# Ten chunks of a gated feed-forward as seven block products in place of eight

## The edit

Chunk 0 stays. For chunks 1 to 10 the product of the chunk's 512x1024 transposed weights and the 1024x1024 transposed activations is cut into 2x2 blocks (gate and up by the halves of the inner size; those halves by the halves of the tokens) and formed with seven block products, in Winograd's form of Strassen's method. The four sums of activation blocks are made once, by VectorE and GpSimd, and split into high and low parts; the four sums of weight blocks are made for each chunk by VectorE, from the raw weights, before ScalarE and GpSimd split them. One block product is 24 matmuls on half the inner size into two PSUM banks, and the eight banks hold four block products. VectorE adds the products up; `first_kept` and `second_kept` are buffers in SBUF. Split factors sit in six slots of the two weight buffers. Loads of x4, of the last gain and of the first hidden rows are put later, since their buffers hold the sums.

```diff
-TAIL_PLAN = (("mk", 2, 4), ("mv", 2, 2), ("outa", 2, 8), ("outb", 2, 8), ("out2", 2, 8), ("mq", 2, 8), ("mo", 2, 8), ("ffu", 11, 8))
+TAIL_PLAN = (("mk", 2, 4), ("mv", 2, 2), ("outa", 2, 8), ("outb", 2, 8), ("out2", 2, 8), ("mq", 2, 8), ("mo", 2, 8), ("ffu", 1, 8))
...
+    WINO = FF // (2 * P) - 1
...
+        moving = ((x_of(xT_hi, 0, 0), x_of(xT_lo, 0, 0)), (x_of(xT_hi, 1, 0), x_of(xT_lo, 1, 0)), t2, t3, t4, t1,
+                  (x_of(xT_hi, 1, 1), x_of(xT_lo, 1, 1)))
...
+        factor = (quarter(0), quarter(1), quarter(0), quarter(2), quarter(3), sum_raw, quarter(1))
...
+        def all_read(eng, s, i):
+            m, place = divmod(s, 7)
+            eng.wait_ge((p1_kept, gate_set, sum_kept, sum_kept, hid_set, up_set, gate_set)[place],
+                        (2, 4, 6, 6, 4, 4, 4)[place] * m + (0, 0, 0, 2, 0, 2, 2)[place] + i + 1)
...
+                def low_factor(s):
+                    pool.wait_ge(w_hi_set, SPLIT + s + 1)
+                    pool.tensor_tensor(slot_of(w_lo, s), factor[s % 7], slot_of(w_hi, s).bitcast(F32), ALU.subtract).then_inc(w_split, 1)
...
+                def factors(m, which):
+                    if which == 0:
+                        for q in (2, 3):
+                            dve.wait_ge(w_in[q], quarter_in(m))
+                        if m:
+                            dve.wait_ge(w_split, SPLIT + 7 * (m - 1) + 6)
+                        dve.tensor_tensor(sum_raw, quarter(2), quarter(3), ALU.add).then_inc(w_sum, 1)
...
+                def x_sums_first():
...
+                    ch.link(dve.tensor_tensor(t1_raw, f32(r12[0]), f32(r11[0]), ALU.subtract))
+                    dve.wait_ge(x_diff, 1)
+                    ch.link(dve.tensor_tensor(t1_raw, t1_raw, t2_raw, ALU.add))
+                    ch.link(dve.tensor_tensor(t2_raw, f32(r22[0]), t1_raw, ALU.subtract))
+                    dve.tensor_tensor(t2_raw, t2_raw, f32(r22[1]), ALU.add).then_inc(x_sum, 1)
...
+                    ch.link(dve.tensor_tensor(t4_raw, f32(r21[0]), t2_raw, ALU.subtract))
+                    low_sum(t2, 1, t2_raw)
+
+                def x_sums_last():
+                    dve.wait_ge(x_diff, 2)
+                    ch.link(dve.tensor_tensor(t3_raw[:], f32(r22[0]), f32(r12[0]), ALU.subtract))
+                    dve.tensor_tensor(t3_raw[:], t3_raw[:], t3_rest[:], ALU.add).then_inc(x_sum, 1)
+                    dve.tensor_tensor(t4_raw, t4_raw, f32(r21[1]), ALU.add).then_inc(x_sum, 1)
+                    low_sum(t3, 2, t3_raw[:])
+                    low_sum(t4, 3, t4_raw)
+                    low_sum(t1, 4, t1_raw)
...
+                        dve.tensor_tensor(rows[:, slot], bank_of(7 * m + 1, i), first_kept(i), ALU.add).then_inc(gate_set, 1)
...
+                        dve.tensor_tensor(second_kept(i), bank_of(7 * m + 2, i), first_kept(i), ALU.add).then_inc(sum_kept, 1)
...
+                x_sums_last()
+                for m in range(WINO):
+                    gate_first(m)
+                    sums_second(m)
+                    if m + 1 < WINO:
+                        for which in range(3):
+                            factors(m + 1, which)
+                    sums_third(m)
+                    hidden_first(m)
+                    if m + 1 < WINO:
+                        factors(m + 1, 3)
+                    up_second(m)
+                    gate_second(m)
+                    hidden_second(m)
+                for i in range(4):
+                    low_hidden(i)
...
                 pe.wait_ge(x_lo, TURNS)
+                for m in range(WINO):
+                    for place in range(7):
+                        s = 7 * m + place
+                        pe.wait_ge(w_split, SPLIT + s + 1)
+                        if m == 0 and 2 <= place < 6:
+                            pe.wait_ge(x_lo, TURNS + place - 1)
+                        xx_hi, xx_lo = moving[place]
+                        ww_hi, ww_lo = slot_of(w_hi, s), slot_of(w_lo, s)
+                        if s == 2:
+                            all_taken(pe, GROUPS)
+                        for i in range(2):
+                            if s >= 4:
+                                all_read(pe, s - 4, i)
+                            for k in range(4):
+                                for part, (xx, ww) in enumerate(((xx_hi, ww_hi), (xx_lo, ww_hi), (xx_hi, ww_lo))):
+                                    ins = pe.matmul(bank_of(s, i), ww[:, k, i * P:(i + 1) * P], xx[:, k],
+                                                    start=(k == 0 and part == 0), stop=(k == 3 and part == 2))
+                            ins.then_inc(mm_done, 1)
```

More of the change, by code:

```diff
@@ L88, in sb, with over @@
     def sb(self, name, shape, dt=F32):
-        return self.ctx.enter_context(self.nc.sbuf_tensor(f"{self.name}_{name}", list(shape), dt))
+        tensor = self.ctx.enter_context(self.nc.sbuf_tensor(f"{self.name}_{name}", list(shape), dt))
+        self.place[name] = self.nc.sbuf_base - 4 * int(np.prod(shape[1:]))
+        return tensor
+    def over(self, name, shape, dt, under, skip):
+        return self.nc.alloc_sbuf_tensor_at(f"{self.name}_{name}", list(shape), dt, offset=self.place[under] + 4 * skip)
     def ps(self, name, shape, dt=F32):
@@ L3167, in loads_of, with quarter_in, down_in @@
         c, q = divmod(piece, 4)
-        return 16 * (c + 1) if c < 14 else 224 + 32 * (c - 13) if c < CHUNKS else 576 + 16 * (c - CHUNKS + 1)
+        return 16 * (c + 1) if c < CHUNKS - 1 else 16 * (CHUNKS + 1)
+    def quarter_in(m):
+        return 16 * (CHUNKS + 2 + m)
+    def down_in(i):
+        return 16 * (CHUNKS + 2 + WINO + i // 4)
     with Stage(nc, name) as st:
@@ L3191, in query, with slot_of, down_slot, hidden_row @@
             return rows[:, 2 * k + h] if k < 4 else xn[:, k - 4, h * BANK:(h + 1) * BANK]
+        x_of = lambda x, kh, half: x[:, 4 * kh:4 * kh + 4, half * BANK:(half + 1) * BANK]
+        four = lambda v: v.rearrange("p a (b n) -> p (a b) n", n=BANK)
+        t1_hi, t1_lo = (st.over(f"t1_{n}", [P, 4, BANK], F32R, "xn", at) for n, at in (("hi", 0), ("lo", 2 * D)))
+        t2_hi, t2_lo = (st.over(f"t2_{n}", [P, 4, BANK], F32R, "ring", at) for n, at in (("hi", 0), ("lo", 2 * D)))
+        t3_raw, t3_rest = (st.over(n, [P, 4, BANK], F32, under, 12 * BANK) for n, under in (("t3_raw", "w_lo"), ("t3_rest", "w_hi")))
+        t1_raw, t2_raw = four(xn[:, 2:4]), four(ring[:, 2:4])
+        t1, t2, t3 = (t1_hi[:], t1_lo[:]), (t2_hi[:], t2_lo[:]), tuple(w[:, 1, 4:8] for w in (w_hi, w_lo))
+        t4 = (x_of(xT_hi, 0, 1), x_of(xT_lo, 0, 1))
+        moving = ((x_of(xT_hi, 0, 0), x_of(xT_lo, 0, 0)), (x_of(xT_hi, 1, 0), x_of(xT_lo, 1, 0)), t2, t3, t4, t1,
+                  (x_of(xT_hi, 1, 1), x_of(xT_lo, 1, 1)))
+        t4_raw = four(gains[:])
+        quarter = lambda q: w_raw[:, 2 * q:2 * q + 2].rearrange("p a (b n) -> p (a b) n", n=2 * P)
+        sum_raw = scratch[:].rearrange("p a b -> p (a b)")[:, 0:2 * BANK].rearrange("p (k n) -> p k n", n=2 * P)
+        factor = (quarter(0), quarter(1), quarter(0), quarter(2), quarter(3), sum_raw, quarter(1))
+        first_kept = lambda i: gains[:, 0, i * BANK:(i + 1) * BANK]
+        second_kept = lambda i: gains[:, 1, i * BANK:(i + 1) * BANK]
+        def slot_of(w, s):
+            at = (4, 5, 0, 1, 2, 3)[s % 6]
+            return w[:, at // 4, 2 * (at % 4):2 * (at % 4) + 2].rearrange("p a (b n) -> p (a b) n", n=2 * P)
+        def down_slot(w, i):
+            at = (i + 2) % 8
+            return w[:, at // 4, 2 * (at % 4):2 * (at % 4) + 2]
+        def hidden_row(m, half, i):
+            return (m + 1) % 2 * 4 + 2 * half + i
         p_ = scratch[:].rearrange("p a b -> p (a b)")[:, 0:4 * MEM].rearrange("p (u m) -> p u m", m=MEM)
@@ L3210, in closing_layers @@
         out_stored, x4_in = st.sems_of("out_stored", 4), st.sems_of("x4_in", 4)
+        x_diff, x_sum, w_sum, p1_kept, sum_kept, gate_set, silu_set, up_set, hid_set = (
+            st.sem(s) for s in ("x_diff", "x_sum", "w_sum", "p1_kept", "sum_kept", "gate_set", "silu_set", "up_set", "hid_set"))
         def taken(eng, G):
@@ L3246, in load_piece, with load_quarter, load_down @@
                         sp.dma_start(w_raw[:, 2 * q:2 * q + 2, j * wid:(j + 1) * wid], src).then_inc(w_in[q], 16)
+                def load_quarter(m, q):
+                    if m == 0:
+                        sp.wait_ge(w_split, SPLIT - 3 + q)
+                    else:
+                        sp.wait_ge(w_split, SPLIT + 7 * (m - 1) + (7, 7, 4, 6)[q])
+                    at = q // 2 * FF + (m + 1) * 2 * P
+                    src = a["w_ffn_in_2"][q % 2 * BANK:(q % 2 + 1) * BANK, at:at + 2 * P].rearrange("(k p) n -> p k n", p=P)
+                    sp.dma_start(quarter(q), src).then_inc(w_in[q], 16)
+                def load_down(i):
+                    q, k = i % 4, i % KB
+                    if i < 4:
+                        sp.wait_ge(w_split, SPLIT + 7 * (WINO - 1) + (7, 7, 4, 6)[q])
+                    else:
```

(198 more changed lines are left out.)

66 lines of the change are left out of this document (48 added, 18 removed).

## The program it belongs to

```python
def _swiglu(h, w_in, w_out):
    gate, up = jnp.split(h @ w_in, 2, axis=-1)
    return (jax.nn.silu(gate) * up) @ w_out
...
        h = _rms_norm(x, ffn_pre_norm[l])
        x = x + _rms_norm(_swiglu(h, w_ffn_in[l], w_ffn_out[l]), ffn_post_norm[l])
```

## Where the time went without the edit

| | before |
|---|---|
| median of 3 runs | 4275.52 us (4272.73 to 4277.03) |
| span of the profiled execution | 4275.4 us |
| TensorE busy | 3876.2 us (91%), 20807 matmuls |
| VectorE busy | 1981.0 us (46%) |
| ScalarE busy | 1928.9 us (45%) |
| GpSimd busy | 1048.2 us (25%) |
| share of line 3819 (TensorE) in the chain of work that ended last | 22% |
| share of line 3837 (TensorE) in it | 6% |

### Profiler output for the unedited kernel

How to read it: one execution, slowest core, us unless ns; L and a number is a source line. 1 busy time by engine, 2 the same in 40 slices (tenths; PEclk the granted TensorE clock), 3 DMA queues, 4 the chain that set the end, 5 groups by cost and what they waited for, 6 DMA issues and landing times. The chain is left out here.

```text
span 4275.4 us, 55107 instructions
## 1 busy us (share of the span) xinstructions
PE 3876.2 (91%) x20807; PEld 3254.4 (76%) x20807; DVE 1981.0 (46%) x3625; ACT 1928.9 (45%) x3433; POOL 1048.2 (25%) x660
## 2 busy tenths in 40 slices
PE   8989998969968999998688865997999999999998
PEld 6879996847746777876588864997888678888886
DVE  4358875267745332220676666773224332000353
ACT  5248765347746555331466553664223342111231
POOL 0024440000013233221223343204431012222342
PEclk9999998879989999999799987998999999999999
DMA  3743223489956222322222222105643033222442
GB/s 120 257 140 97 50 50 123 162 323 420 421 224 213 79 84 89 109 93 79 65 70 64 71 68 90 40 26 192 209 136 119 20 114 105 77 69 79 136 144 101
DMA packets 337176, 548.40 MB, mean 128 GB/s; under 512 B 117091, under 2 KB 210147, under 8 KB 325859
## 3 DMA queue, kind: packets, MB, share of 16 engines
q1 hardware_dynamic: 318988, 478.76, 33.8%
q10 hardware_dynamic: 10720, 39.85, 2.4%
q0 software_dynamic: 7200, 26.22, 1.6%
HBM read 400.63 MB, written 144.11 MB: 127 GB/s over the span
## 5 line engine op out<-in xcount | busy, mean ns | idle before, releaser
L3387 POOL TENSOR_TENSOR end_w_lo<-end_w_raw,end_w_hi 128x1024 fp32r<-128x1024 f32 x144 | 353.5, 2464 | 836.6 <-ACT end_w_hi L3576 836.5
L3819 PE MATMUL end_ps<-end_xT_hi,end_w_hi 128*128 128x512 f32 (+1 forms) x896 | 345.5, 386 | 4.2 <-DVE end_xT_lo L3416 2.4
L3819 PE MATMUL end_ps<-end_xT_lo,end_w_hi 128*128 128x512 f32 (+1 forms) x896 | 343.5, 383 | 0.0
L3819 PE MATMUL end_ps<-end_xT_hi,end_w_lo 128*128 128x512 f32 (+1 forms) x896 | 343.4, 383 | 0.0
L3576 ACT ACTIVATE end_w_hi<-end_w_raw 128x1024 fp32r<-128x1024 f32 x144 | 149.9, 1054 | 269.1 <-PE end_ps L3819 139.9
L2732 POOL TENSOR_TENSOR mid_w_lo<-mid_w_raw,mid_w_hi 128x1024 fp32r<-128x1024 f32 (+1 forms) x64 | 153.0, 2396 | 406.3 <-ACT mid_w_hi L2920 406.3
L3090 PE MATMUL mid_ps<-mid_w_hi,mid_xT_hi 128*128 128x512 f32 x576 | 228.8, 397 | 2.8 <-DVE mid_xT_lo L2794 2.8
L3090 PE MATMUL mid_ps<-mid_w_lo,mid_xT_hi 128*128 128x512 f32 x576 | 224.5, 390 | 0.0
L3090 PE MATMUL mid_ps<-mid_w_hi,mid_xT_lo 128*128 128x512 f32 x576 | 224.4, 390 | 0.0
L3548 DVE TENSOR_TENSOR end_rows<-end_rows,end_ps 128x512 f32<-128x512 f32 x44 | 30.2, 687 | 417.5 <-PE end_ps L3819 417.5
L3819 PE MATMUL end_ps<-end_w_hi,end_xT_hi 128*128 128x512 f32 x544 | 214.5, 394 | 0.0
(11 more groups left out here) (584 smaller groups left out, 10393.5 us busy)
## 6 DMA issues: line engine op xcount, KB each, us to landing
moe_wgu<-in_w_gate_up SPq DMA_DIRECT2D x34, 2048.0 KB, 12.1
moe_wd<-in_w_down SPq DMA_DIRECT2D x34, 1024.0 KB, 14.6
mid_w_raw<-in_w_in SPq DMA_DIRECT2D x60, 512.0 KB, 4.0
end_w_raw<-in_w_ffn_in SPq DMA_DIRECT2D x88, 256.0 KB, 3.2
end_w_raw<-in_w_ffn_out SPq DMA_DIRECT2D x44, 512.0 KB, 3.6
expert_rows<-moe_out ACTq DMA_DIRECT2D x34, 512.0 KB, 11.2
in_tail<-mid_y SPq DMA_DIRECT2D x56, 256.0 KB, 2.1
qkvT<-mid_conv SPq DMA_DIRECT2D x24, 512.0 KB, 4.4
```

The source lines that it names most:

```text
L3387: pool.tensor_tensor(halves(w_lo, piece), w_raw[:, 2 * q:2 * q + 2], halves(w_hi, piece).bitcast(F32), ALU.subtract).then_inc(w_split, 1)
L3819: ins = pe.matmul(o_, lhsT, rhs, start=(k == 0 and part == 0), stop=(k == KC - 1 and part == 2))
```

## Expected

TensorE, busy without a gap, was taken to pace the feed-forward chunks: 4275.5 less 54.3 for 240 removed matmuls plus 8 for waits at the two ends gives 4229 us, range 4219 to 4255, with 0.91 on faster by over 0.2%.

## Timing with the edit

The kernel now needs 1.1% less time.

| | before | after |
|---|---|---|
| median | 4276.27 us (4272.73 to 4281.74, 4 runs) | 4229.95 us (4228.68 to 4232.06, 4 runs) |
| span of the profiled execution | 4275.4 us | 4226.9 us |
| TensorE busy, matmuls | 3876.2 us, 20807 | 3818.0 us, 20567 |
| VectorE busy | 1981.0 us | 2188.2 us |
| GpSimd busy | 1048.2 us | 1144.3 us |

The ratio is 0.9891, 95% interval 0.9877 to 0.9905: the kernel is faster by 46 us (41 to 53 by the interval).

What follows compares the result with a forecast made beforehand.

Steps and rivals of the forecast that it cites:

- The price of a matmul: Feed-forward chunks: TensorE issues a matmul every 0.226 us, so removing 240 over ten chunks saves 54.3 us.
- No wait in the steady rounds: Rounds of chunks 1 to 10: added VectorE work, 17 to 27 us in 38, fits without making TensorE wait.
- the rival in which VectorE sets the round: Rounds: VectorE's new work is its own limit, the gain being what VectorE left over; no chance of its own given.
- The strongest way to the other side: Rounds: all 22 VectorE operations take 2.48 us, a round 54.5 us, the kernel 4387 us; slower overall had 0.04.
- The two ends: Start and end of the changed chunks: TensorE waits give back 3 us and 5 us, 8 in sum.
- The end: Before the output projection: sum, SiLU, multiplication and low part of the first hidden row cost 3 to 6 us, say 5.
- The start: Activation sums, about 2.4 us each, begin halfway through chunk 0 and delay products 3 to 5: 0 to 8, say 3.

## Looking back

### Why the prediction was right

The forecast was 4229 us, from 4276; 4230 was measured. The main cause of the gain is the removal of 240 of the 1920 matmuls of chunks 1 to 10 from an engine that ran without a gap. Two runs show it from both sides: with one block product of each round issued twice, so that the number of matmuls was that of before, the changed kernel took 4282 us, 6 us more than the kernel before; and the kernel before with 24 matmuls a chunk left out, and nothing else of the change, took 4223 us, 53 us less.

Point by point:

- The price of a matmul. The forecast took 0.226 us from one matmul to the next (442 in 100 us) and not the 0.39 us that one lasts in the table of groups, 54.3 us for 240. In the traces the stretch from the layer ahead to the output projection shrinks by 54.4 us when only the matmuls go, and grows by 53.7 us when they are put back. With 0.39 us the forecast would have taken off 94 us, where 54 went.
- No wait in the steady rounds. The forecast expected none, with VectorE at work for 17 to 27 us of the 38 us of a round and GpSimd for 17. In a window of 300 us with the change they work 149.8 and 138.3 us, which is 19.0 and 17.5 us a round, and TensorE is busy all 300 us. With every weight sum of nine rounds formed a second time VectorE was busy 228 us of the 300, and TensorE issued the same 1325 matmuls. So the rival in which VectorE sets the round was not near: half of its time is free.
- The strongest way to the other side, every VectorE operation of a round as long as 2.48 us beside GpSimd, did not come about since only operations with both inputs in SBUF stretch, and only where they find GpSimd at work. Of the 22 in a round 16 read a PSUM bank (the forecast counted 18), and the eight groups of 20 that they make took 0.671 to 0.700 us, whether GpSimd ran or not. Only the four weight sums and the two multiplications of the second half have both inputs in SBUF: one group of weight sums took 1.21 us at best and 2.81 in the median. One group of each kind, minimum, median and maximum ns:

```profile
L3685 DVE TENSOR_TENSOR end_gains<-end_ps,end_gains x20: 672/677/692, 3624.3 to 3958.1; 128x512 f32<-128x512 f32 x20
...
L3611 DVE TENSOR_TENSOR end_w_raw<-end_w_raw x10: 1211/2810/2812, 3568.3 to 3916.4; 128x1024 f32<-128x1024 f32 x10
```

- The two ends. The forecast gave back 3 us at the start and 5 us at the end, 8 in sum; the stretch as a whole shows 5.8 us (435.2 with the change against 429.4 for the shortened kernel of before). That the time came within 1 us of the forecast is in part luck: this term was 2 us too large, and the times scatter by more than that.
- The end. The forecast let a sum, SiLU, a multiplication and the low part of the first hidden row follow the last product, 3 to 6 us. The trace shows these four in this order, but TensorE waited only 2.9 us for them, 1.8 us more than the 1.1 us before the change, which the forecast did not take off.
- The start. The 3 us of the forecast were met in size (2.3, 0.4 and 0.3 us), but by luck. It looked for the wait at products 3 to 5, behind the activation sums, and 2.3 us came earlier, in chunk 0, where the seventh group needed the PSUM bank of the third. VectorE, which works in order, stood in the first weight sums while GpSimd formed two differences of the activations, and emptied that bank only afterwards. The activation sums themselves were priced at 2.4 us "by four times the best row"; four times 0.68 is 2.7, and where GpSimd was still each took 2.29 us.

The end, first VectorE's sum, then ScalarE's SiLU, VectorE's multiplications (the second of the two runs behind SiLU) and the low parts; TensorE goes on at 3966.4 us. The columns are start, duration, engine, line, operands, number in the merged row:

```profile
3963.59 0.69 DVE L3696 TENSOR_TENSOR end_rows<-end_ps,end_gains 128x512 f32<-128x512 f32 x1 [2.03 <-PE end_ps L4149]
3964.32 0.63 ACT L3855 ACTIVATE end_rows<-end_rows 128x512 f32<-128x512 f32 x1 [2.08 <-DVE end_rows L3696]
3964.20 1.47 DVE L3703 TENSOR_TENSOR end_rows<-end_rows,end_gains 128x512 f32<-128x512 f32 x2
3965.59 6.32 DVE L3563 TENSOR_TENSOR end_xT_lo<-end_ring,end_xT_hi 128x512 fp32r<-128x512 f32 x3
```

The start, in the same columns. VectorE with the change:

```profile
3553.73 3.32 DVE L3599 TENSOR_TENSOR end_scratch<-end_w_raw 128x1024 f32<-128x1024 f32 x1
3557.16 5.44 DVE L3603 TENSOR_TENSOR end_w_raw<-end_w_raw 128x1024 f32<-128x1024 f32 x1
3562.70 5.44 DVE L3607 TENSOR_TENSOR end_w_raw<-end_scratch,end_w_raw 128x1024 f32<-128x1024 f32 x1
3568.25 1.23 DVE L3611 TENSOR_TENSOR end_w_raw<-end_w_raw 128x1024 f32<-128x1024 f32 x1
3569.39 1.28 DVE L3769 TENSOR_TENSOR end_rows<-end_rows,end_ps 128x512 f32<-128x512 f32 x2
```

GpSimd in the same microseconds:

```profile
3553.58 2.39 POOL L3477 TENSOR_TENSOR end_w_lo<-end_w_raw,end_w_hi 128x1024 fp32r<-128x1024 f32 x1 [3.98 <-ACT end_w_hi L3825]
3555.93 5.58 POOL L3509 TENSOR_TENSOR end_ring<-end_xT_lo 128x2048 f32<-128x2048 f32 x1
3561.48 5.58 POOL L3509 TENSOR_TENSOR end_t_rest<-end_xT_lo 128x2048 f32<-128x2048 f32 x1
```

And TensorE's last matmul ahead of the wait and its first behind it, released by the multiplication of line 3769:

```profile
3567.44 0.39 PE L4127 MATMUL end_ps<-end_xT_lo,end_w_hi 128*128 128x512 f32 x1
...
3570.13 0.50 PE L4127 MATMUL end_ps<-end_xT_hi,end_w_hi 128*128 128x512 f32 x1 [2.30 <-DVE end_rows L3769]
```

Four sums of the same size took 3.32, 5.44, 5.44 and, once GpSimd was still, 1.23 us. With these sums moved behind the multiplications this wait went, but the fourth product then waited 2.0 us, and the time, 4226.5 us, could not be told from 4230: the change of order moved most of the wait and did not remove it.

The waits add up to 4.8 us more than before, the stretch to 5.8, since a wait costs TensorE more than its idle time. Around the wait of 2.30 us the two starts lie 2.69 us apart (3567.44 and 3570.13), 2.46 more than the 0.226 of the steady pace, and the matmul after that is another 0.11 late. Counted so, from start to start, the four waits of the changed kernel cost 6.9 us and the one of before 1.3: 5.6 of the 5.8 us.

### What to carry to other kernels

Where TensorE runs without a gap at full clock, price a matmul by the distance from one to the next (matmuls in a window over its length), not by its duration in the table of groups: here 0.226 against 0.389 us. Fewer multiplications for more additions pay as long as the additions fit into the idle time of the other engines round by round; look at the start and the end of the loop too, where one-time sums and an in-order queue meet. Price a wait of TensorE by the distance between the starts around it, and look at the granted clock behind it. Put sums where one operand is in PSUM, or keep GpSimd still while VectorE adds two SBUF operands.

### What the runs showed of the hardware

VectorE and GpSimd took turns, and did not share, where VectorE's operation had two inputs in SBUF and GpSimd's read SBUF too. In the timeline of the start above GpSimd's operations end at 3555.97, 3561.51 and 3567.06 us and VectorE's at 3557.05, 3562.60 and 3568.14 us: each time 1.08 or 1.09 us later, a little less than the 1.23 us that the sum takes alone. GpSimd pays too: its 128x2048 subtraction took 5.58 us when a VectorE sum was pending ahead of it, and, in the run with the weight sums moved, 4.61 us when it had started first:

```profile
3550.41 4.61 POOL L3509 TENSOR_TENSOR end_ring<-end_xT_lo 128x2048 f32<-128x2048 f32 x1
3554.97 5.60 POOL L3509 TENSOR_TENSOR end_t_rest<-end_xT_lo 128x2048 f32<-128x2048 f32 x1
```

The Trainium skill, page "SBUF — State Buffer", section "Who interferes with whom", says that a VectorE instruction with two SBUF inputs contends with a GpSimd instruction that reads SBUF, that whoever comes first holds the shared ports for its whole instruction, and that VectorE with at most one SBUF input, outside its 2-port modes, does not contend. This trace agrees on all three: 5.44 against 1.23 us for the first, the ends 1.08 us apart for the second, and 0.672 to 0.692 us for the sums with a PSUM operand for the third.

The granted clock of TensorE fell behind some waits and not behind others of the same length. With the weight sums formed twice TensorE stood 3.4 us, and right behind that seven matmuls were 0.42 to 0.43 us apart in place of 0.226, which is the lower of its two clock levels; the clock was 0.83 in the mean of those 10 us. With one block product of each round issued twice it stood 2.9 us ahead of the output projection, and the clock was 0.66 in the 10 us behind; with the change alone it stood 2.9 us at the same place and kept 1.00. What decides between the two is not shown here.
